# Hybrid attention and MLP layer: order of the last MLP item and of the final norm

## What was changed

The last item is computed row by row: `last_up(t)` computes all 512 hidden features of one row with matmuls of 128 columns into one `JB` buffer, and the order on TensorE is up(31) row 0, down(30) rows 0 and 1, up row 1, down(30) rows 2 and 3, down(31) row 0, up row 2, down(31) row 1, up row 3, down(31) rows 2 and 3. The final norm has a tile of its own, `stf`, with a slot for each row. Rows 8, 10 and 12 get the gain on GpSimd and the scale on ScalarE. Row 15: its first half is multiplied by the gain on VectorE ahead of the norm and scaled on ScalarE, its second half is finished on VectorE; GpSimd adds the two partial sums of squares as part of the second mean operation.

```diff
--- before.py
+++ after.py
@@ -96,6 +96,7 @@
         mhalf1 = sb("mhalf1", [128, 1])
         warm = sb("warm", [128, 1])
         st4 = sb("st4", [128, 3, 4])
+        stf = sb("stf", [128, 4, 16])
         hmask = sb("hmask", [128, 4, 8])
         kms = sb("kms", [128, 4, 16])
         kmf = sb("kmf", [128, 4, 16])
@@ -291,7 +292,7 @@
         d_w1 = [sem("d_w1_%d" % i) for i in range(2)]
         d_w2 = [sem("d_w2_%d" % i) for i in range(2)]
         t_op, v_h1, a_ssq, p_rs3, v_hn = sem("t_op"), sem("v_h1"), sem("a_ssq"), sem("p_rs3"), sem("v_hn")
-        p_vv3, p_sm, p_gm, a_out = sem("p_vv3"), sem("p_sm"), sem("p_gm"), sem("a_out")
+        p_vv3, p_sm, p_gm, a_out, v_hg = sem("p_vv3"), sem("p_sm"), sem("p_gm"), sem("a_out"), sem("v_hg")
         v_ls, v_lnd, t_lnx, v_lne = sem("v_ls"), sem("v_lnd"), sem("t_lnx"), sem("v_lne")
         t_up, a_rl, v_ff, t_dn, v_acc, v_out, d_y = (sem("t_up"), sem("a_rl"), sem("v_ff"), sem("t_dn"), sem("v_acc"),
                                                    sem("v_out"), sem("d_y"))
@@ -774,6 +775,14 @@
                                         start=(k == 0), stop=(k == 7))
                     t_up.on(ins)
 
+            def last_up(t):
+                pe.wait_ge(a_rl.h, 123 + t)
+                for ft in range(4):
+                    for k in range(8):
+                        ins = pe.matmul(JB[t % 2][:, 128 * ft:128 * (ft + 1)], lhsT=W1B[1][:, k, ft * 128:(ft + 1) * 128],
+                                        rhs=HN[:, k, 1536 + 128 * t:1664 + 128 * t], start=(k == 0), stop=(k == 7))
+                t_up.on(ins)
+
             def mlp_down(ii, tis=range(4)):
                 fb, tc = ITEMS[ii]
                 if tc == 0:
@@ -786,8 +795,10 @@
                         pe.wait_ge(v_h1.h, 15 + u)
                     for half in range(2):
                         for ft in range(4):
-                            if half == 0 and ti == 0:
+                            if half == 0 and ti == 0 and ii < 31:
                                 pe.wait_ge(v_ff.h, 4 * ii + ft + 1)
+                            if half == 0 and ft == 0 and ii == 31:
+                                pe.wait_ge(v_ff.h, 4 * ii + ti + 1)
                             ins = pe.matmul(SA[ti % 2][:, half * 512:(half + 1) * 512], lhsT=FF[:, ii % 2, ft, 128 * ti:128 * (ti + 1)],
                                             rhs=W2B[:, fb % 2, ft, half * 512:(half + 1) * 512], start=(ft == 0), stop=(ft == 3))
                         if ii == 31 and ti == 3 and half == 0:
@@ -808,11 +819,15 @@
             for ii in range(30):
                 mlp_up(ii + 1)
                 mlp_down(ii)
-
-            for t in range(4):
-                mlp_up(31, [t])
-                mlp_down(30, [t])
-            mlp_down(31)
+            last_up(0)
+            mlp_down(30, [0, 1])
+            last_up(1)
+            mlp_down(30, [2, 3])
+            mlp_down(31, [0])
+            last_up(2)
+            mlp_down(31, [1])
+            last_up(3)
+            mlp_down(31, [2, 3])
 
 
         @block.scalar
@@ -920,10 +935,17 @@
                         act.wait_ge(v_ff.h, u - 1)
                     a_rl.on(act.activation(out=rl[:, ft % 2, :], in_=JB[ft % 2][:], func=AF.Relu))
 
-            def scale_out(i):
-                act.wait_ge(p_gm.h, (i - 8) // 2)
+            def scale_out(n, i):
+                act.wait_ge(p_gm.h, n)
                 act.wait_ge(p_rs3.h, 17 + i)
-                a_out.on(act.activation(out=H1[i], in_=H1[i], func=AF.Copy, scale=st4[:, 2, i % 4:i % 4 + 1]))
+                a_out.on(act.activation(out=H1[i], in_=H1[i], func=AF.Copy, scale=stf[:, 2, i:i + 1]))
+
+            def ssq_out(i, half=None):
+                act.wait_ge(v_acc.h, 113 + i if half != 1 else 129)
+                act.wait_ge(a_ssq.h, 16 + i if half != 1 else 32)
+                cols = slice(0, 1024) if half is None else slice(512 * half, 512 * half + 512)
+                to = stf[:, 0, i:i + 1] if half != 1 else stf[:, 3, 0:1]
+                a_ssq.on(act.activation(out=junk[:, cols], in_=H1[i][:, cols], func=AF.Square, accum_out=to))
 
             rms_act(0, 0)
             rms_act(1, 1)
@@ -937,29 +959,31 @@
                 turn_hn(i)
                 if i == 14:
                     up_act(0, [2, 3])
-            for ii in range(32):
-                fb, tc = ITEMS[ii]
-                if ii + 1 < 31:
-                    up_act(ii + 1)
-                if fb == 7:
-                    if ii == 30:
-                        up_act(31, [0])
-                    for ti in range(4):
-                        if ii == 30 and ti < 3:
-                            up_act(31, [ti + 1])
-                        i = 4 * tc + ti
-                        act.wait_ge(v_acc.h, 4 * ii + ti + 1)
-                        no = 16 + i
-                        act.wait_ge(p_rs3.h, no - 3)
-                        act.wait_ge(a_ssq.h, no)
-                        if i < 15:
-                            a_ssq.on(act.activation(out=junk, in_=H1[i], func=AF.Square, accum_out=st4[:, 0, no % 4:no % 4 + 1]))
-                        else:
-                            a_ssq.on(act.activation(out=junk[:, 0:512], in_=H1[i][:, 0:512], func=AF.Square, accum_out=st4[:, 0, 3:4]))
-                            act.wait_ge(v_acc.h, 129)
-                            a_ssq.on(act.activation(out=junk[:, 512:1024], in_=H1[i][:, 512:1024], func=AF.Square, accum_out=st4[:, 1, 3:4]))
-                        if i in (12, 15):
-                            scale_out({12: 10, 15: 12}[i])
+            for ii in range(0, 28):
+                up_act(ii + 1)
+            for ii in (28, 29):
+                up_act(ii + 1)
+                for i in range(4 * (ii - 28), 4 * (ii - 28) + 4):
+                    ssq_out(i)
+            up_act(31, [0])
+            ssq_out(8)
+            up_act(31, [1])
+            ssq_out(9)
+            scale_out(1, 8)
+            ssq_out(10)
+            ssq_out(11)
+            up_act(31, [2])
+            ssq_out(12)
+            scale_out(2, 10)
+            up_act(31, [3])
+            ssq_out(13)
+            scale_out(3, 12)
+            ssq_out(14)
+            ssq_out(15, 0)
+            ssq_out(15, 1)
+            act.wait_ge(v_hg.h, 1)
+            act.wait_ge(p_rs3.h, 32)
+            a_out.on(act.activation(out=H1[15][:, 0:512], in_=H1[15][:, 0:512], func=AF.Copy, scale=stf[:, 2, 15:16]))
 
 
         @block.vector
@@ -1266,9 +1290,32 @@
                         dve.wait_ge(t_dn.h, 4 * (ii - 1))
                     v_ff.on(dve.tensor_tensor(out=FF[:, ii % 2, ft, :], in0=rl[:, ft % 2, :], in1=rl[:, ft % 2, :], op=ALU.mult))
 
+            def last_ff(t):
+                dve.wait_ge(a_rl.h, 125 + t)
+                dve.wait_ge(t_dn.h, 120)
+                r = rl[:, t % 2, :].rearrange("p (f t) -> p f t", f=4)
+                v_ff.on(dve.tensor_tensor(out=FF[:, 1, :, 128 * t:128 * t + 128], in0=r, in1=r, op=ALU.mult))
+
+            def acc(ii, ti):
+                u = 4 * ii + ti
+                i = 4 * (ii % 4) + ti
+                dve.wait_ge(t_dn.h, u + 1)
+                if ii < 4:
+                    dve.wait_ge(v_h1.h, 16)
+                    dve.wait_ge(v_hn.h, 16)
+                else:
+                    dve.wait_ge(v_acc.h, u - 15)
+                if u < 127:
+                    v_acc.on(dve.tensor_tensor(out=H1[i], in0=SA[ti % 2][:], in1=H1[i], op=ALU.add))
+                else:
+                    for half in range(2):
+                        cols = slice(512 * half, 512 * half + 512)
+                        dve.wait_ge(t_dn.h, 128 + half)
+                        v_acc.on(dve.tensor_tensor(out=H1[i][:, cols], in0=SA[1][:, cols], in1=H1[i][:, cols], op=ALU.add))
+
             def finish(i, cols=slice(0, 1024)):
                 dve.wait_ge(p_rs3.h, 17 + i)
-                v_out.on(dve.scalar_tensor_tensor(out=H1[i][:, cols], in0=H1[i][:, cols], scalar=st4[:, 2, i % 4:i % 4 + 1], in1=gfin[:, cols],
+                v_out.on(dve.scalar_tensor_tensor(out=H1[i][:, cols], in0=H1[i][:, cols], scalar=stf[:, 2, i:i + 1], in1=gfin[:, cols],
                                                   op0=ALU.mult, op1=ALU.mult))
 
             def last_heads():
@@ -1294,36 +1341,37 @@
                     last_heads()
                 if i == 14:
                     up_dve(0, [2, 3])
+            for ii in range(28):
+                up_dve(ii + 1)
+                for ti in range(4):
+                    acc(ii, ti)
             dve.wait_ge(d_gf.h, 16)
-            for ii in range(32):
-                fb, tc = ITEMS[ii]
-                if ii + 1 < 31:
-                    up_dve(ii + 1)
+            for ii in (28, 29):
+                up_dve(ii + 1)
                 for ti in range(4):
-                    i = 4 * tc + ti
-                    if ii == 30:
-                        up_dve(31, [ti])
-                    u = 4 * ii + ti
-                    dve.wait_ge(t_dn.h, u + 1)
```

(96 more changed lines are left out.)

## The program it belongs to

```python
D_MODEL = 1024; BATCH = 4; SEQ = 4096; D_FF = 4 * D_MODEL; EPS = 1e-6

def rms_norm(x, g):
    xf = x.astype(jnp.float32)
    y = xf * lax.rsqrt(jnp.mean(xf * xf, axis=-1, keepdims=True) + EPS)
    return (y * g.astype(jnp.float32)).astype(x.dtype)

def reference(x, g_mix_norm, w_in, b_glu, w_dw, b_dw, g_conv_ln, b_conv_ln,
              w_out, g_mlp_norm, w_mlp_in, w_mlp_out, g_final):
...
    for l in range(DEPTH):
        xn = rms_norm(h, g_mix_norm[l])
        proj = xn @ w_in[l]
...
        mixed = jnp.concatenate([attn, conv], axis=-1)
        h = h + mixed @ w_out[l]
        hn = rms_norm(h, g_mlp_norm[l])
        ff = jnp.square(jax.nn.relu(hn @ w_mlp_in[l]))
        h = h + ff @ w_mlp_out[l]
    return rms_norm(h, g_final)
```

## Baseline

| | before |
|---|---|
| time, median of 3 runs (lowest to highest) | 1070.89 us (1070.66 to 1070.9) |
| profiled execution: span of the slowest core (core 3) | 1070.3 us |
| spans of all cores | 1058.2 to 1070.3 us |
| busy: TensorE, VectorE, ScalarE, GpSimd | 94%, 56%, 46%, 18% |
| up matmuls (L773), 128x512 x1024 | 226.9 us |
| down matmuls (L791), 128x512 x1024 | 227.2 us |
| VectorE add of a row (L1314), mean | 1224 ns |
| VectorE square (L1267), mean | 692 ns |
| ScalarE relu (L921), mean | 597 ns |

### Its profile

The page is one execution under the profiler, slowest core; times in us unless marked ns, Lnnn a source line. Parts: engine busy times, 40 slices in busy tenths (PEclk is TensorE's granted clock), DMA queues, the critical chain, the costliest instruction groups (busy, mean ns, idle before and its releaser), DMA issues.

```text
span 1070.3 us, 17498 instructions; the slowest of 8 cores (1058.2 to 1070.3 us)
## 1 busy us (share of the span) xinstructions
PE 1003.6 (94%) x5362; PEld 473.5 (44%) x5362; DVE 601.7 (56%) x938; ACT 489.5 (46%) x653; POOL 193.0 (18%) x321
## 2 busy tenths in 40 slices
PE   3989989999999998999898899999999999999995
PEld 2444544455444454454333344444444444444442
DVE  2675456415431334896966555555555555555577
ACT  4644355566766767899972221111111111111144
POOL 2112025004300130203501221010101010100025
PEclk9999999999999999999999999999999999999998
DMA  8988244325422227416748972222222223130024
GB/s 273 311 228 259 82 116 115 119 60 150 106 62 57 65 44 146 96 41 149 148 161 165 118 109 40 40 40 40 40 40 40 40 28 52 18 62 1 1 119 197
DMA packets 72569, 106.49 MB, mean 99 GB/s; under 512 B 25088, under 2 KB 46208, under 8 KB 71936
## 3 DMA queue, kind: packets, MB, share of 16 engines
q1 hardware_dynamic: 38592, 79.56, 25.4%
q0 software_dynamic: 16128, 20.98, 12.9%
q10 hardware_dynamic: 17760, 4.84, 3.1%
HBM read 104.44 MB, written 17.63 MB: 114 GB/s over the span
## 4 chain that ended last, share of the span: by engine, by line
PE 81%; DMA 5%; DVE 4%; issue 4%; ACT 3%; POOL 1%; SPq 1%; ACTq 0%; DVEq 0%; POOLq 0%
PE ps_JB L773 20%; PE ps_SA L791 19%; PE ps_SA L613 10%; PE ps_JB L674 10%; PE ps_OB L636 8%; PE ps_JB L669 4%; PE ps_SA L756 3%; ACT sb_BIG L890 2%; DMA sb_BIG<-sb_BIG 2%; PE ps_JB L636 2%; PE ps_SA L674 1%; PE ps_TB L647 1%; DMA sb_BIG<-x_loc 1%; PE ps_SA L669 1%; DMA sb_dn<-sb_BIG 1%
## 5 line engine op out<-in xcount | busy, mean ns | idle before, releaser
L890 ACT ACTIVATE sb_BIG<-ps_SA 128x1024 bf16<-128x1024 f32 (+1 forms) x288 | 277.8, 998 | 60.7 <-PE ps_SA L613 41.7
L921 ACT ACTIVATE sb_BIG<-ps_JB 128x512 f32<-128x512 f32 x128 | 76.2, 597 | 337.2 <-PE ps_JB L773 333.8
L791 PE MATMUL ps_SA<-sb_BIG 128*128 128x512 bf16 x1024 | 227.2, 379 | 2.9 <-DVE sb_BIG L1314 2.9
L773 PE MATMUL ps_JB<-sb_BIG 128*128 128x512 bf16 x1024 | 226.9, 379 | 0.9 <-ACT sb_BIG L921 0.9
L1314 DVE TENSOR_TENSOR sb_BIG<-ps_SA,sb_BIG 128x1024 f32<-128x1024 f32 x127 | 155.5, 1224 | 51.9 <-PE ps_SA L791 51.5
L613 PE MATMUL ps_SA<-sb_BIG 80*128 80x512 bf16 (+3 forms) x640 | 174.4, 353 | 9.9 <-ACT sb_BIG L890 6.7
L1267 DVE TENSOR_TENSOR sb_BIG<-sb_BIG 128x512 bf16<-128x512 f32 x128 | 88.4, 692 | 133.0 <-ACT sb_BIG L921 133.0
L773 PEld LDWEIGHTS ps_JB<-sb_BIG 128*128 128x128 bf16 x1024 | 100.0, 98 | 122.2 <-issue 1.9
L791 PEld LDWEIGHTS ps_SA<-sb_BIG 128*128 128x128 bf16 x1024 | 96.8, 98 | 127.7 <-issue 21.9
L636 PE MATMUL ps_OB<-sb_BIG 128*128 128x512 bf16 (+3 forms) x512 | 133.5, 351 | 5.3 <-DVE sb_BIG L1231 5.0
L674 PE MATMUL ps_JB<-sb_BIG 128*128 128x512 bf16 x544 | 133.7, 378 | 3.2 <-DVE sb_BIG L1192 3.2
(11 more groups left out here) (142 smaller groups left out, 872.6 us busy)
## 6 DMA issues: line engine op xcount, KB each, us to landing
sb_BIG<-x_loc SPq DMA_DIRECT2D x48, 512.0 KB, 6.6
sb_BIG<-w_in SPq DMA_DIRECT2D x10, 1024.0 KB, 13.9
sb_BIG<-w_m POOLq DMA_DIRECT2D x64, 128.0 KB, 4.7
sb_BIG<-w_m POOLq DMA_DIRECT2D x32, 256.0 KB, 6.0
y<-sb_BIG SPq DMA_DIRECT2D x15, 512.0 KB, 2.7
sb_BIG<-r_scratch SPq DMA_DIRECT2D x16, 256.0 KB, 4.9
sb_BIG<-k_scratch SPq DMA_DIRECT2D x8, 512.0 KB, 5.9
k_scratch<-sb_BIG SPq DMA_DIRECT2D x24, 128.0 KB
```

Source lines behind the costliest of these rows:

```text
L773: ins = pe.matmul(JB[ft % 2][:], lhsT=W1B[fb % 2][:, k, ft * 128:(ft + 1) * 128], rhs=HN[:, k, 512 * tc:512 * (tc + 1)], start=(k == 0), s ...
L791: ins = pe.matmul(SA[ti % 2][:, half * 512:(half + 1) * 512], lhsT=FF[:, ii % 2, ft, 128 * ti:128 * (ti + 1)], rhs=W2B[:, fb % 2, ft, half ...
L890: a_exp.on(act.activation(out=PTb[:, wi % 3, 0:w], in_=SA[wi % 2][:, 0:w], func=AF.Exp, scale=0.125))
L921: a_rl.on(act.activation(out=rl[:, ft % 2, :], in_=JB[ft % 2][:], func=AF.Relu))
```

## On the chip

The edit hardly moved the run time (+0.39%).

The ratio of the times after to before is 1.0039, 95% interval 1.0024 to 1.0054: the change makes the kernel about 4.2 us slower (2.6 to 5.8). The range given, 1066.2 to 1073.0 us, does not hold that: 1070.89 us times the ratio is 1075.1 us.

A forecast was written before the change was run, and what follows sets the result against it. The prediction took TensorE to bound the MLP until about 1048 us, then the handing round between engines. It summed +2 us at TensorE's end and -2.5 us behind it to -0.5 us: 1070.2 us, range 1066.2 to 1073.0.

The forecast's parts named there:

- The step on TensorE's end: End of the last matmul: 1060 to 1063 us instead of 1059.7, entered in the sum as +2 us.
- The first stall: Last item: the first gain multiply keeps VectorE from freeing a PSUM buffer for about 1.5 to 3.5 us.
- The strongest way to the other side: End of the kernel: GpSimd wins each meeting, both VectorE operations lose 2 us, and the end is 1072.5 us.
- The step on the width of the matmuls: Last item's up matmuls, 128 columns wide: 32 take about 1.95 us against 1.7; four steps cost up to 1 us.
- The step on the tail: Behind TensorE's end, 10.6 us before: new row 15 handling saves about 2 to 2.5 us, entered as -2.5.
- the two engines exclude each other: End of the kernel: GpSimd and VectorE exclude each other where both read only SBUF; squaring and finish step aside for multiplies.

## Afterwards

### Why the prediction was wrong

**The main cause.** The kernel got 0.39% slower because GpSimd's multiply of row 8 falls where the new order has no slack. The square of the second row of the last item is held for it, 2.83 us instead of 0.69; the sum behind that square frees the PSUM buffer late; TensorE stands 3.30 us. With that one multiply cut to one column and everything else of the change kept, the stall was 1.15 us and the kernel took 0.9997 (0.9978 to 1.0016) of the time before. With the multiply kept and only the finish of row 7 on VectorE moved behind this square and the sum after it, the stall of 3.30 us was gone, 1.86 us of stall came back ahead of the last two rows, and the ratio was 1.0017 (0.9996 to 1.0038).

**The steps that failed, in short.** The prediction added +2 us at TensorE's end and -2.5 us behind it to -0.5. On the four cores that kept the clock TensorE's end moved by +1.5 us and the part behind it by +0.5 instead of -2.5: the miss is in the tail. On the four that lost the clock TensorE's end moved by +4.8 to 6.0 us: the fall of the clock and what followed it had no term. A small slip besides: -0.5 from 1070.89 is 1070.4, not 1070.2, and -2.5 is the far end of its own 2 to 2.5.

**What made a stall of 3.3 us cost more than 3.3 us.** On four of eight cores in the profiled execution TensorE came out of the stall at the lower clock, 0.50 of full speed. On the slowest core eight down matmuls took 3.57 us instead of 1.89 and the 32 up matmuls behind them 3.06 instead of 1.95, 2.8 us together. That moved the last rows against GpSimd's third multiply: it came ahead of the finish of row 11, on which the last square waits, and TensorE stood another 1.74 us. On the cores that kept the clock this second stall is absent. With the stall filled by 14 matmuls that nobody reads, all eight cores kept the clock, none had the second stall, and from the start of the last item to the end it was 36.3 to 36.7 us on all of them, where the change itself had 36.2 to 38.4. In the time of the kernel this is not shown: with the stall filled the ratio to before was 1.0054 (1.0027 to 1.0081), no lower than the change's own.

**The step on TensorE's end.** The prediction had the cores' last matmul between 0.3 and 3.3 us later than before. On the cores that kept the clock it was 1.5 us later (25.07 against 23.57 us from the start of the last item), inside that; on the others it was 4.8 to 6.0 us later. The first stall was forecast well, 1.5 to 3.5 us against 3.30. The prediction also had the third multiply delay the last square; it did so only on the cores with the fallen clock, 1.74 us. What the sum lacked was the clock, and with it the meeting of that multiply with the finish of row 11. The strongest way to the other side, that GpSimd wins each meeting and two VectorE operations lose 2 us each, is what the slowest core shows (the square lost 2.14 us, the finish of row 11 1.9, 3.19 against 1.28); its 1072.5 us had no clock in it.

**The step on the width of the matmuls.** Up to 1 us was put down for four steps of 32 matmuls of 128 columns. On a core that kept the clock they follow each other like this:

```profile
1047.52 1.95 PE L782 MATMUL ps_JB<-sb_BIG 128*128 128x128 bf16 x32
1049.30 1.89 PE L802 MATMUL ps_SA<-sb_BIG 128*128 128x512 bf16 x8
1051.03 1.95 PE L782 MATMUL ps_JB<-sb_BIG 128*128 128x128 bf16 x32
1052.82 3.81 PE L802 MATMUL ps_SA<-sb_BIG 128*128 128x512 bf16 x16
```

From start to start a step of 32 takes 1.79 us instead of the 1.73 of a step of 8: 0.24 us for all four. The prediction set 1.95 us of busy time for 32 against 1.7 us from start to start for 8, whose busy time is 1.89 us. 1.79 us for 32 is 55.9 ns each. The Trainium skill, TensorE: Matmul & The Clock Gate, section "Wait — 56ns, not 53.3ns?", measures 55.6 ns from start to start at 128 columns and 215.7 ns at 512, at the full clock. This trace agrees, with 55.9 ns and 216 ns.

**The step on the tail.** The prediction took 2 to 2.5 us off behind TensorE's end. On the slowest core it was 1.8 us less (8.86 against 10.64). On the cores that kept the clock it was 0.5 us more (11.17). The new handling of row 15 gave less than the 2 to 2.5 us: the 5.28 us from the last sum of squares to the last finish on the slowest core became 3.63, and 3.96 to 3.97 on the cores that kept the clock, 1.3 to 1.65 less; against the three cores whose clock had fallen before the change, with 4.16 to 4.49, it is at most 0.9. GpSimd's last two operations still wait for VectorE's finishes of rows 13 and 14: on the slowest core they took 1.04 and 1.33 us, where such operations take 0.19 and 0.55 alone. And ScalarE now scales row 12, which waits for the third multiply, ahead of the squares of rows 14 and 15. The prediction named that order and gave it no term of its own; on the cores that kept the clock the last sum of squares came 4.15 us behind TensorE's end instead of 2.53, 1.6 us more. With the scaling of row 12 moved last it came after 2.41 us, but the last stores then took 1.3 to 2.2 us longer, depending on the core, and the kernel was not faster than with the change (ratio to before 1.0035, 1.0011 to 1.0059). With the old order of the MLP put back and the norm left as changed, TensorE ended 1.5 us earlier than before the change and the last sum of squares came 2.9 us later: 36 us from the start of the last item instead of 34.4.

**Adding the two parts.** TensorE's end and the tail were added as if one began where the other stopped. Before the change three of the eight cores lost their clock in a stall of 2.45 us and ended their matmuls 1.4 to 1.6 us later than the others, and from the start of the last item to the end they still took 34.2 to 34.6 us, like the rest. On the slowest core of before, the chain that ended last leaves TensorE out after its stall: it goes from VectorE's sum at 1054.62 us over ScalarE's sum of squares to GpSimd's multiply at 1058.66 us and the norms behind it. After the change the chain that ended last runs through TensorE's last rows on the slowest core, whose clock fell, and through GpSimd's second and third multiply on core 5, whose clock stayed; the sums of the other cores fall in with one or the other.

**What held.** That the two engines exclude each other was right, and so was which operations are touched. VectorE's finish and square, with both inputs in SBUF, waited for the multiplies; the sum, with one input in PSUM, took its usual 1.22 us beside a multiply when the finish of row 7 had been moved away. The Trainium skill says the same in SBUF — State Buffer, section "Who interferes with whom": a VectorE instruction with two SBUF inputs contends with a GpSimd instruction that reads SBUF, and the later one is blocked entirely. The traces agree with 2.83 us instead of 0.69, which is 2.14 us of a multiply of 2.36 us and the square's own time.

### What to carry to other kernels

Before interleaving two streams more tightly, write down for each PSUM buffer how long it may take to come free; here, for the buffer of row 10, it fell from 3.45 us (one up step and one down row, 1.73 us each) to 1.73 us (one down row), while a single GpSimd multiply of 128x1024 can hold VectorE for 2.36 us. Put on VectorE first what TensorE waits for, and what only the output waits for behind it: moving one line took the stall of 3.30 us away, though 1.86 us of stall came back in two pieces further on. On an engine that works in order, an operation that waits for the slowest helper belongs behind the work that does not, and the stores that may then bunch have to be counted too; here they took back two thirds of the gain on two cores and all of it on a third. The two moves together, or with the old order of the MLP, were not measured.

### What the runs showed of the hardware that was not expected

The same stall of 3.30 us left the clock at 1.00 on four cores and at 0.50 on four others of the same execution, and in another execution with the same stall on five; the stall of 2.45 us before the change cost three cores their clock. With the stall of 1.15 us no core of sixteen lost it while it still had matmuls to run. The Trainium skill, TensorE: Matmul & The Clock Gate, section "What's actually happening", has a monitor that watches activity in windows that run free of the kernel. The spread over cores agrees with it, since eight cores with the same stall fall on different sides; no run here shows the windows themselves.

GpSimd's wait for VectorE has two lengths when two finishes follow each other. The mean of row 15, issued during the first of them, came in between on three cores (1.04 us) and only behind the second on the other five (2.15 us), in one execution of the changed kernel.
